# Squares of a norm added on GpSimd down to two tiles, the sum over channels at the end of the first raw unit, and another order of PSUM banks for the raw units of a feed-forward

**Profiler page.** The page is one execution under the profiler, slowest core; times in us unless marked ns, Lnnn a source line. Parts: engine busy times, 40 slices in busy tenths (PEclk is TensorE's granted clock), DMA queues, the critical chain, the costliest instruction groups (busy, mean ns, idle before and its releaser), DMA issues.

```text
span 1529.5 us, 29830 instructions
## 1 busy us (share of the span) xinstructions
PE 1501.2 (98%) x12620; PEld 1465.4 (96%) x12622; DVE 1183.8 (77%) x1480; ACT 793.3 (52%) x906; POOL 53.2 (3%) x61
## 2 busy tenths in 40 slices
PE   9989999999999999999999999999999999999998
PEld 7979999998799999999999999999999999999998
DVE  7979888697668887877778797777977778785544
ACT  6656554565465444644446574444644456564443
POOL 1001000010010000000000010000000000100000
PEclk9999999999999999999999999999999999999999
DMA  7505897545238885488964349886498854355551
GB/s 300 199 25 173 343 320 264 193 146 182 76 111 305 323 304 195 166 319 316 329 243 145 137 166 342 318 328 249 178 337 326 314 186 170 126 197 193 195 196 71
DMA packets 59810, 344.19 MB, mean 225 GB/s; under 512 B 6800, under 2 KB 7312, under 8 KB 28752
## 3 DMA queue, kind: packets, MB, share of 16 engines
q1 hardware_dynamic: 58752, 340.80, 61.6%
q0 software_dynamic: 544, 1.97, 0.3%
q10 hardware_dynamic: 432, 0.27, 0.1%
HBM read 341.96 MB, written 1.05 MB: 224 GB/s over the span
## 4 chain that ended last, share of the span: by engine, by line
PE 81%; DVE 11%; ACT 4%; issue 3%; DMA 1%; SPq 0%; ACTq 0%; DVEq 0%
PE PS L753 38%; PE PS L764 23%; PE PS L674 7%; DVE wl L1467 4%; PE PS L728 3%; PE PS L652 3%; DVE Z L1806 2%; DVE MV L1486 2%; PE PS L661 1%; ACT wh L1035 1%; PE PS L817 1%; DMA raw<-weights 1%; DVE RS L1499 1%; DVE T L1505 1%; PE PS L842 1%
## 5 line engine op out<-in xcount | busy, mean ns | idle before, releaser
L1467 DVE TENSOR_TENSOR wl<-raw,wh 128x2048 fp32r<-128x2048 f32 (+2 forms) x256 | 569.9, 2230 | 226.7 <-ACT wh L1035 225.7
L1035 ACT ACTIVATE wh<-raw 128x2048 fp32r<-128x2048 f32 (+2 forms) x256 | 478.2, 1870 | 440.7 <-PE PS L753 257.7
L753 PE MATMUL PS<-HP,wh 128*128 128x256 f32 x3456 | 590.4, 275 | 3.2 <-ACT WK L1122 3.2
L753 PEld LDWEIGHTS PS<-HP,wh 128*128 128x128 f32 x3456 | 519.9, 188 | 3.6 <-issue 3.6
L753 PE MATMUL PS<-HP,wl 128*128 128x256 f32 x1728 | 475.2, 275 | 0.0
L764 PE MATMUL PS<-MV,wh 128*128 128x256 f32 x2112 | 362.1, 275 | 0.0
L753 PEld LDWEIGHTS PS<-HP,wl 128*128 128x128 f32 x1728 | 324.4, 188 | 0.0
L764 PEld LDWEIGHTS PS<-MV,wh 128*128 128x128 f32 x2112 | 317.7, 188 | 0.0
L764 PE MATMUL PS<-MV,wl 128*128 128x256 f32 x1056 | 290.4, 275 | 0.0
L764 PEld LDWEIGHTS PS<-MV,wl 128*128 128x128 f32 x1056 | 198.2, 188 | 0.0
L1566 DVE SCALAR_TENSOR_TENSOR ada<-ada,AR 128x1024 f32<-128x1024 f32 x144 | 172.9, 1219 | 0.0
(11 more groups left out here) (268 smaller groups left out, 1365.2 us busy)
## 6 DMA issues: line engine op xcount, KB each, us to landing
raw<-weights SPq DMA_DIRECT2D x242, 1024.0 KB, 5.3
ada<-ada_w SPq DMA_DIRECT2D x144, 512.0 KB, 6.8
raw<-weights SPq DMA_DIRECT2D x6, 768.0 KB, 4.2
raw<-weights SPq DMA_DIRECT2D x4, 576.0 KB, 5.5
X<-x SPq DMA_DIRECT2D x2, 512.0 KB, 5.7
raw<-weights SPq DMA_DIRECT2D x2, 512.0 KB, 6.9
out<-Z SPq DMA_DIRECT2D x4, 256.0 KB, 2.3
AR<-c POOLq DMA_DIRECT2D x1, 512.0 KB, 8.6
```

Source lines behind the costliest of these rows:

```text
L753: last = mm(bank(bk, m * S, S), lhsT=w(a, k, m * P, P), rhs=H[b][:, k, :], start=m == 0 and k == 0 and (a, b) == (0, 0), stop=False, skip_ ...
L1035: last = A_(dst(wh), src, ACT.Copy)
L1467: last = tt(dst(wl), src, dst(wh).bitcast(F32), ALU.subtract)
```

**Starting point.**

- time, median of 3 runs: 1532.28 us (1532.23 to 1532.34)
- the profiled execution: 1531.45 us, span 1529.5 us
- TensorE busy (PE, of the span): 98%
- VectorE busy: 77%
- ScalarE busy: 52%
- GpSimd busy: 3%
- granted TensorE clock, mean: 0.997 of full speed
- chain that ended last, by engine: PE 81%, DVE 11%, ACT 4%, issue 3%, DMA 1%

**Computes.**

```python
def rmsnorm(x, g):
    xf = x.astype(jnp.float32)
    y = xf * lax.rsqrt(jnp.mean(xf * xf, axis=-1, keepdims=True) + EPS)
    return (y * g.astype(jnp.float32)).astype(x.dtype)

def conv_glu_ffn(h, w_gate, w_up, conv_w, conv_b, w_down):   # ffn0, ffn1
    g = causal_dwconv(h @ w_gate, conv_w) + conv_b
    return (jax.nn.silu(g) * (h @ w_up)) @ w_down

def modulate(h, shift, scale):
    return h * (1 + scale[:, None, :]) + shift[:, None, :]

def swiglu(h, w_gate, w_up, w_down):                          # fa0, fb0, fa1, fb1
    return (jax.nn.silu(h @ w_gate) * (h @ w_up)) @ w_down
...
    h = rmsnorm(x, ffn_norm_g[layer])
    x = x + conv_glu_ffn(h, ...)
...
    h = modulate(rms_norm(x, ffn1_norm[l]), sh1, sc1)
    x = x + 0.5 * g1[:, None, :] * swiglu(h, ...)
```

**Patch.** GpSimd now adds all squares of a norm: in each half of the eight tiles two adds of pairs and one of the results, so that two tiles (0 and 4) are left for every norm. TensorE sums these two with ones after the last matmul of the first raw unit; it stood between the high and the low products of that unit, over three tiles (mix0, ffn0, mix1, ffn1, fb0, fb1) or five (fa0, w0, fa1, w1). The raw units of a feed-forward go to banks 4, 2, 0 and 6 (and the one behind each) in place of 4, 6, 4, 6. The waits change with them: the third and fourth units wait for no result to be taken out of their banks, the first down unit waits for the second gate result (and the first up result) to be out, and the wait for the second up result stands before every odd block.

```diff
@@ -272,6 +272,7 @@
 OD_OUT_BANK = [6, 0, 1, 2]
 QK_BANK = [4, 5, 6, 2, 7, 3]
 EV_ORDER = [6, 8, 7, 9, 0, 1, 2, 3, 4, 5]
+RAW_BANK = ((4, 2), (0, 6))
 EV_BANK = {4: 4, 5: 5, 6: 6, 7: 7, 8: 2, 9: 3}
 OD_ORDER = list(range(13))
 W_ORDER = [2, 3, 4, 0, 1]
@@ -284,12 +285,7 @@
     FILL[_name] = _n
     _n += _k
 
-SUM_PARTS = {"fa0": 1, "w0": 1, "fa1": 1, "w1": 1}
 NORMS = ["mix0", "ffn0", "mix1", "ffn1", "fa0", "w0", "fb0", "fa1", "w1", "fb1", "final"]
-SUM_AT, _n = {}, 0
-for _name in NORMS:
-    SUM_AT[_name] = _n
-    _n += SUM_PARTS.get(_name, 3)
 
 
 ADA_SUMS = {"ffn0": 3, "ffn1": 3, "fa0": 4, "fb0": 4, "fa1": 4}
@@ -583,17 +579,13 @@
             def add_squares(name):
 
                 v, sq = 4 * NORMS.index(name), cols(WK, 0, KD)
-                for c in range(2):
-                    pool.wait_ge(sq_ready, v + c + 1)
-                    pool.tensor_tensor(sq[:, 2 * c, :], sq[:, 2 * c, :], sq[:, 2 * c + 1, :],
-                                       ALU.add).then_inc(ev("sq_pair"), 1)
-                pool.wait_ge(ev("sq_pair"), 2 * NORMS.index(name) + 2)
-                pool.tensor_tensor(sq[:, 0, :], sq[:, 0, :], sq[:, 2, :], ALU.add).then_inc(sq_sum, 1)
-                if name not in SUM_PARTS:
-                    for c in (2, 3):
+                for h in range(2):
+                    for c in (2 * h, 2 * h + 1):
                         pool.wait_ge(sq_ready, v + c + 1)
                         pool.tensor_tensor(sq[:, 2 * c, :], sq[:, 2 * c, :], sq[:, 2 * c + 1, :],
-                                           ALU.add).then_inc(sq_sum, 1)
+                                           ALU.add).then_inc(ev("sq_pair"), 1)
+                    pool.wait_ge(ev("sq_pair"), v + 2 * h + 2)
+                    pool.tensor_tensor(sq[:, 4 * h, :], sq[:, 4 * h, :], sq[:, 4 * h + 2, :], ALU.add).then_inc(sq_sum, 1)
 
             def zero_keys(l):
 
@@ -632,7 +624,7 @@
             mm = pe.matmul
             H, F = (HH, HL), (FH, FL)
 
-            def raw_unit(n, dst, shift, first=None, between=None, narrow=P):
+            def raw_unit(n, dst, shift, first=None, after=None, narrow=P):
 
                 whole = first != "mix0"
                 w = weights(n, KD) if whole else weights(n, KD, ready=ev("hi_first"))
@@ -651,8 +643,6 @@
                                            ((split_done, n + 1) if part[0] else (ev("lo_first"), 1)))
                             mm(bank(dst + m, 0, width, slice(0, rows[m])), lhsT=w(a, k, m * P, rows[m]), rhs=XH[:, k, 0:width],
                                start=k == 0 and a == 0, stop=False, skip_group_check=True)
-                if first:
-                    between()
                 for part in parts:
                     for m in range(2):
                         for k in part:
@@ -661,6 +651,8 @@
                             last = mm(bank(dst + m, 0, S, slice(0, rows[m])), lhsT=w(0, k, m * P, rows[m]), rhs=XL[:, k, :],
                                       start=False, stop=k == KD - 1, skip_group_check=True)
                 last.then_inc(w_used, 1)
+                if first:
+                    after()
 
             def product(dst, lhs, rhs, k_tiles, first=True, fill=None):
 
@@ -692,16 +684,12 @@
 
             def norm(name):
 
-                parts = (0, 4, 6) if name not in SUM_PARTS else (0, 4, 5, 6, 7)
-                for i, t in enumerate(parts):
-                    if t == 0 or name not in SUM_PARTS:
-                        pe.wait_ge(sq_sum, SUM_AT[name] + i + 1)
-                    else:
-                        pe.wait_ge(sq_ready, 4 * NORMS.index(name) + t // 2 + 1)
+                for i, t in enumerate((0, 4)):
+                    pe.wait_ge(sq_sum, 2 * NORMS.index(name) + i + 1)
                     if name == "mix0" and t == 0:
                         pe.wait_ge(const_in, 16)
                     last = mm(bank(7, 0, S), lhsT=cn("ones"), rhs=cols(WK, 0, KD)[:, t, :],
-                              start=i == 0, stop=i == len(parts) - 1)
+                              start=i == 0, stop=i == 1)
                 last.then_inc(stat, 1)
 
             def project(n, bk, k_tiles=KD, fill=None, token=False, narrow=P):
@@ -769,18 +757,18 @@
                             turn_out(0)
                     last.then_inc(w_used, 1)
 
-                raw_unit(n0, 4, shift, first=name, between=lambda: norm(name))
+                raw_unit(n0, 4, shift, first=name, after=lambda: norm(name))
+                raw_unit(n0 + 1, RAW_BANK[0][1], shift)
+                raw_unit(n0 + 2, RAW_BANK[1][0], shift)
                 pe.wait_ge(root, NORMS.index(name) + 1)
-                raw_unit(n0 + 1, 6, shift)
-                pe.wait_ge(g_sum, 2 * f + 1)
-                raw_unit(n0 + 2, 4, shift)
+                raw_unit(n0 + 3, RAW_BANK[1][1], shift)
                 pe.wait_ge(u_sum, 2 * f + 1)
-                raw_unit(n0 + 3, 6, shift)
+                pe.wait_ge(g_sum, 2 * f + 2)
                 down(n0 + 4, 0, 0, begins=True)
-                pe.wait_ge(g_sum, 2 * f + 2)
-                pe.wait_ge(u_sum, 2 * f + 2)
 
                 def block(j, b, off=0):
+                    if b % 2:
+                        pe.wait_ge(u_sum, 2 * f + 2)
                     pe.wait_ge(g_act, j + fb - 1)
                     wide(n0 + 5 + 3 * b, 4 + 2 * (b % 2), off, whole=name if b == 0 else None)
                     pe.wait_ge(f_ready, j + fb)
@@ -851,7 +839,7 @@
 
             def first_units(n0, name):
 
-                raw_unit(n0, 0, False, first=name, between=lambda: norm(name))
+                raw_unit(n0, 0, False, first=name, after=lambda: norm(name))
                 raw_unit(n0 + 1, 4, False)
                 raw_unit(n0 + 2, 2, False)
                 if name == "mix0":
@@ -942,7 +930,7 @@
             for l in range(2):
                 ffn(2 + 2 * l, f"fa{l}")
                 n0 = U0[f"w_in{l}"]
-                raw_unit(n0, 5, True, first=f"w{l}", between=lambda: norm(f"w{l}"))
+                raw_unit(n0, 5, True, first=f"w{l}", after=lambda: norm(f"w{l}"))
                 raw_unit(n0 + 1, 0, True)
                 raw_unit(n0 + 2, 2, True, narrow=64)
                 for u in range(3, 5):
@@ -1580,11 +1568,12 @@
                     start = isinstance(j, int) and j < 2
                     E = WK[:, 2048 + par * 512:2560 + par * 512] if start else bank(4 + 2 * par)
                     U = G if start else bank(5 + 2 * par)
+                    gb, ub = RAW_BANK[j] if start else (0, 0)
                     if start:
                         dve.wait_ge(w_used, ng + 1)
-                        ins = tt(pairs(E if conv else C), PS[:, 4:6, 0:S], over(RS[:, 0:S], 2), ALU.mult)
+                        ins = tt(pairs(E if conv else C), PS[:, gb:gb + 2, 0:S], over(RS[:, 0:S], 2), ALU.mult)
                         if not conv:
-                            ins = dve.tensor_reduce(BI[:, 4 * j:4 * j + 2], PS[:, 4:6, S:RW], AX.X, ALU.add)
+                            ins = dve.tensor_reduce(BI[:, 4 * j:4 * j + 2], PS[:, gb:gb + 2, S:RW], AX.X, ALU.add)
                         ins.then_inc(g_sum, 1)
                     early = conv and start and j == 1
                     if early:
@@ -1605,9 +1594,9 @@
                     ada_some(0)
                     if start:
                         dve.wait_ge(w_used, nu + 1)
-                        ins = tt(pairs(G), PS[:, 6:8, 0:S], over(RS[:, 0:S], 2), ALU.mult)
+                        ins = tt(pairs(G), PS[:, ub:ub + 2, 0:S], over(RS[:, 0:S], 2), ALU.mult)
                         if not conv:
-                            ins = dve.tensor_reduce(BI[:, 4 * j + 2:4 * j + 4], PS[:, 6:8, S:RW], AX.X, ALU.add)
+                            ins = dve.tensor_reduce(BI[:, 4 * j + 2:4 * j + 4], PS[:, ub:ub + 2, S:RW], AX.X, ALU.add)
                         ins.then_inc(u_sum, 1)
                         dve.wait_ge(u_sum, 2 * f + j + 1)
                     else:
```

**Forecast.** TensorE was taken to bound the kernel at nearly full clock, with VectorE close behind where norms give way to raw units. Gains of 1.4 + 0.2 = 1.6 us off 1532.28 gave 1530.7 us, range 1528.0 to 1533.4.

**Outcome.** New time over old: 1.0096, so slower.

The changed kernel takes 1546.05 us (median of 4 runs, 1543.52 to 1549.43), the kernel before 1532.26 us (4 runs, 1530.77 to 1532.34). The ratio is 1.0096, with a 95% interval of 1.0084 to 1.0108 (the two medians alone give 1.0090): slower by 13.8 us, where 1.6 us less had been forecast. The profile after is of the execution of 1549.43 us, the longest of the four, and its span is 1547.6 us against 1529.5 before, 18.1 us more.

The account below looks back on a forecast made before the run.

Parts of the forecast that it names:

- 18 fewer matmuls with ones, 7.8 us of TensorE's time: In the norms: 18 of 38 matmuls with ones go, at 0.43 us each, 7.8 us.
- The first down unit will wait for the second gate result, and VectorE decides when that is: In feed-forwards: the first down unit needs the second gate result out of PSUM, at 649.29 us in fa0.
- VectorE's reciprocal follows two splits and its time doesn't change; the later sum is just ready: In fa0's norm: the reciprocal at 632.00 is set by two splits; the later sum should just be ready by then.
- 0.36 us gained in each of four feed-forwards, 0.1 us in two: Down unit 0.36 us sooner in fa0, fb0, fa1, fb1 (1.4 together); next block 0.1 us sooner in ffn0 and ffn1.
- No gain before the mixers, and no loss: Before the mixers: VectorE's splits and reciprocals set the pace, so nothing was counted there.
- The clock: TensorE's clock: taken as nearly full, with no term for it in the sum.
- The strongest way to the other side: Ten norms: late statistic pushes VectorE's list back about 0.5 us each, ending at 1536 us; slower by over 0.2%: 0.08.

**Why the prediction was wrong.**

**The main cause.** The change makes GpSimd add squares while VectorE does the low parts of X and the weight splits that stand ahead of the norm's reciprocal. VectorE gets slower beside those adds: in fa0 six low parts took 3.91 us instead of 2.94 and two splits 5.03 instead of 4.48. The reciprocal comes 0.55 us later in five of the nine norms after the first and 1.5 us in four, 8.8 us together, and as VectorE's list sets the pace there, the kernel gets later by it. With GpSimd's old adds put back into the changed kernel, the two took 2.94 and 4.48 us again. What shows it is the kernel before with three adds of useless data in four norms: the reciprocals came 4.6 us later together and the time rose by 4.4 us, from 1531.42 to 1535.84. The whole change but for the bank order, that is the new adds and the sum at the end of the first raw unit, took 1543.51 us, 12.1 us more than before. The Trainium skill, page "SBUF — State Buffer", section "Who interferes with whom", says that a VectorE instruction with two inputs in SBUF contends with a GpSimd instruction that reads SBUF. The runs agree: both slowed operations have two such inputs, and the useless adds, which read only constants, slow them too. An operation of VectorE with one of its inputs in PSUM (X<-PS,X) took 0.69 us beside an add, as it did alone.

The place of the sum is a limit just behind this one. In four of the nine norms (ffn0, ffn1, fb0, fb1) the root ended only 0.03 us ahead of the reciprocal, so there some 0.07 of the 0.55 us are the root's. With GpSimd's adds and the three or five summed tiles of before, but the sum still at the end of the unit, the reciprocals came 7.3 us later together and the kernel took 1541.13 us: taking the adds back alone doesn't bring the time back.

**The second cause.** TensorE gets through its raw units and then stands still, 2.1 us in fa0, and behind that the granted clock is 0.50 (1.2 GHz) for a while: a first down unit of 5.44 us took 7.3 us. In the profiled execution this cost some 7.7 us in five places. Executions seem to differ in how often it happens: the changed kernel's two runs of 1548.26 and 1549.43 us have a mean granted clock of 0.992, the two of 1543.52 and 1543.85 us one of 0.995 and 0.996. With the standstill filled by matmuls on zeros the clock stayed at 1.00 there, the unit took 5.75 us and the kernel 1542.83 us. The Trainium skill, page "TensorE: Matmul & The Clock Gate", section "What's actually happening", says that a gate on the array's clock follows what TensorE has been doing. The trace agrees: 1.00 up to the standstill, 0.50 soon behind it.

Point by point:

- *18 fewer matmuls with ones, 7.8 us of TensorE's time.* Right in count (76 passes became 40) and rightly not counted as gain beyond the next step, as the gate results that VectorE takes out set the pace of the raw units.
- *The first down unit will wait for the second gate result, and VectorE decides when that is.* Right in place. In fa0 TensorE was forecast to be there 0.9 us ahead of it and was there 2.1 us ahead.
- *VectorE's reciprocal follows two splits and its time doesn't change; the later sum is just ready.* This is the step that failed. In five norms the order held, since the reciprocal follows the splits at once and the root was ready 1.9 us sooner in fa0, but the splits and low parts themselves became longer. I took their durations of before for those after, with GpSimd's longer work in the same microseconds. For the sum's place, "just ready" was right as a tie in ffn0, ffn1, fb0 and fb1 (0.03 us), but only because VectorE was late itself.
- *0.36 us gained in each of four feed-forwards, 0.1 us in two.* It came in the start of the down unit and was lost in its length. In the changed kernel's fa0 the unit began 0.10 us behind the second gate result, where it had begun 0.42 us behind. But a first down unit that TensorE has waited for takes some 5.75 us in place of 5.44 with the clock up, and 7.3 us with the clock down. With the new bank order alone it began 0.32 us sooner in fb0, counted from the reciprocal, and took 5.73 us. That kernel's five runs with the clock up have a median of 1530.74 us beside 1531.42 us of the kernel before; the other five pay some 3 us for falls of the clock, and the median of all is 1532.10.
- *No gain before the mixers, and no loss.* Wrong: mix1 lost 0.54 us, w1 1.50 and w0 2.83, as VectorE's list sets the pace in them too.
- *The clock.* Not in the sum at all. The profile before had no standstill of 2 us there, but the forecast itself made one in ffn0: the first down unit had begun at 146.16 us, TensorE would get there sooner without its bank waits, and the unit wasn't to start before 147.83. I gave that idle time no price beyond itself. The trace before shows a price elsewhere: in the first mixer TensorE stood still for 2.93 us up to 91.02, and the granted clock is 0.50 from 91 to 97 us.
- *The strongest way to the other side,* each of ten norms pushing VectorE's list back by 0.5 us, had the right place and sign, but gave the late sum as its reason, was sized at 5 us in ten norms against 8.8 measured in nine, left out the clock, and got little weight (slower by over 0.2%: 0.08).

**What to carry to other kernels.**

Work given to an idle engine isn't free if a second engine gets slower beside it: look at what the critical engine does in exactly those microseconds and whether its operations slow down where the two already overlap. Where a shorter list on TensorE meets a wait that hasn't moved, the gain becomes idle time, and here standstills of some 2 us cost about 1.6 us more each where the clock fell behind them. Before taking time out of an engine, ask what it will wait for next, and if it must wait anyway, leave it something to do.

**What the runs showed that I had not expected.**

- Three GpSimd adds of 128 x 256 (2.27 us) beside VectorE made it 1.13 us later, though they share no data. In the changed kernel, adds of 3.45 us in place of 0.90 made it 1.51 us later.
- A fall of the clock isn't certain, neither at the same place nor by the length of the standstill. The kernel with only the bank order changed took 1530.45 us at a mean granted clock of 0.998 and 1534.67 us at 0.995. In one execution of the changed kernel waits of 1.92 us in w0 and in w1, ahead of the same kind of unit, were followed by 0.50 in w0 and by 1.00 in w1. With the adds and the sum's place alone 1.83 us in fa1 brought a fall and 1.99 us in fa0 none. In the kernel before, 1.62 us of waiting ahead of a block of ffn0 (up to 153.38) left the clock at 1.00.
- The first down unit took 5.7 us in place of 5.44 when TensorE had just waited, at a granted clock of 1.00 (5.76 us in fa0 behind the matmuls on zeros, 5.73 in fb0 with the bank order alone). About half of it is lost overlap: in the kernel before the unit's first matmuls begin at 649.55 us, 0.16 us before the last of the unit ahead end at 649.71, and behind a wait there is nothing to begin under. Another 0.1 us is in the first two matmuls, 0.50 us in place of 0.39. The raw units show the same: 32 matmuls of fb0 took 4.11 us behind a wait in the kernel before, those of the next unit 3.84.
